# Sorting the picks by expert: rows gathered and transposed once, read by every expert as a window of 128 columns

**Trace summary.** How to read it: one execution, slowest core, us unless ns; L and a number is a source line. 1 busy time by engine, 2 the same in 40 slices (tenths; PEclk the granted TensorE clock), 3 DMA queues, 4 the chain that set the end, 5 groups by cost and what they waited for, 6 DMA issues and landing times.

```text
span 708.1 us, 13349 instructions
## 1 busy us (share of the span) xinstructions
PE 679.2 (96%) x4892; PEld 624.5 (88%) x4892; DVE 572.1 (81%) x817; ACT 402.6 (57%) x542; POOL 274.5 (39%) x233
## 2 busy tenths in 40 slices
PE   8999999998999989989999999999999999988995
PEld 5999999998989889648999999999999999966884
DVE  5599999986684753658888898888898988967785
ACT  6331322344541222477888888888888888752222
POOL 1151397789247220023433434444344544210101
PEclk9999999999999999999999999999999999998999
DMA  9551421320056281716899989999999999674211
GB/s 290 190 149 56 141 75 60 99 81 12 1 183 223 93 277 64 282 45 247 321 344 329 350 336 369 343 352 385 389 363 383 377 354 371 237 284 171 75 60 59
DMA packets 51438, 156.14 MB, mean 221 GB/s; under 512 B 8842, under 2 KB 30538, under 8 KB 38331
## 3 DMA queue, kind: packets, MB, share of 16 engines
q1 hardware_dynamic: 35905, 133.97, 52.2%
q10 hardware_dynamic: 9346, 12.13, 5.1%
q0 software_dynamic: 6144, 9.45, 3.9%
HBM read 149.83 MB, written 17.59 MB: 236 GB/s over the span
## 4 chain that ended last, share of the span: by engine, by line
PE 76%; DVE 8%; issue 5%; POOL 4%; DMA 3%; ACT 2%; ACTq 0%; POOLq 0%; SPq 0%; DVEq 0%
PE bank L564 70%; PE bank L568 7%; DMA out<-front 2%; DVE front L1636 1%; POOL uext L2140 1%; DVE front L1637 1%; DVE z L1326 1%; DMA uext<-expert_rows 1%; DVE front L1663 1%; POOL z L2227 1%; POOL grs L2220 1%; POOL uext L2139 1%; ACT front L2050 1%; DVE z L1471 1%; DVE scratch L1129 1%
## 5 line engine op out<-in xcount | busy, mean ns | idle before, releaser
L564 PE MATMUL bank<-ring_parts,hT_high 128*128 128x256 f32 (+1 forms) x1260 | 184.5, 289 | 0.1
L564 PEld LDWEIGHTS bank<-ring_parts,hT_high 128*128 128x128 f32 x1260 | 165.4, 189 | 4.1 <-DVE ring_parts L1229 0.3
L1359 DVE TENSOR_TENSOR ring_parts<-ring,catT_parts 128x2048 fp32r<-128x2048 f32 x64 | 146.0, 2282 | 1.0 <-ACT catT_parts L1897 1.0
L564 PE MATMUL bank<-catT_parts,hT_high 128*128 128x256 f32 (+1 forms) x1042 | 140.3, 285 | 1.7 <-DVE hT_high L1518 0.8
L564 PEld LDWEIGHTS bank<-catT_parts,hT_high 128*128 128x128 f32 x1042 | 128.9, 189 | 2.9 <-DVE hT_high L1518 1.0
L1897 ACT ACTIVATE catT_parts<-ring 128x2048 fp32r<-128x2048 f32 x64 | 123.3, 1926 | 6.7 <-PE bank L564 4.6
L1504 DVE TENSOR_TENSOR ring_parts<-ring,down_high 128x2048 fp32r<-128x2048 f32 x31 | 71.1, 2294 | 24.3 <-ACT down_high L1987 24.3
L1198 DVE SCALAR_TENSOR_TENSOR bank<-uext,cpar,bank 128x512 f32<-128x512 f32 x116 | 86.8, 748 | 0.0
L2283 POOL DMA_INDIRECT expert_rows<-front,cur_code x32 | 31.9, 996 | 130.7 <-issue 111.0
L2120 POOL TENSOR_TENSOR ring_parts<-ring,ring_parts 128x2048 fp32r<-128x2048 f32 x11 | 51.7, 4702 | 58.8 <-ACT ring_parts L1712 58.8
L564 PE MATMUL bank<-down_high,cv_parts 128*128 128x512 f32 x248 | 65.1, 404 | 0.0
(11 more groups left out here) (310 smaller groups left out, 1174.0 us busy)
## 6 DMA issues: line engine op xcount, KB each, us to landing
ring<-in_w_expert_gate SPq DMA_DIRECT2D x32, 1024.0 KB, 7.1
ring<-in_w_expert_up SPq DMA_DIRECT2D x32, 1024.0 KB, 7.9
ring<-in_w_expert_down SPq DMA_DIRECT2D x32, 1024.0 KB, 6.2
ring<-in_w_in SPq DMA_DIRECT2D x12, 1024.0 KB, 7.1
ring<-in_w_out SPq DMA_DIRECT2D x4, 1024.0 KB, 5.0
ring<-in_w_ple_gate SPq DMA_DIRECT2D x4, 1024.0 KB, 9.6
catT<-in_x_prompt SPq DMA_DIRECT2D x4, 512.0 KB, 5.0
z<-in_x_prompt SPq DMA_DIRECT2D x4, 512.0 KB, 6.1
```

Of the source, the lines that this page charges most:

```text
L564: return nc.tensor.matmul(out, lhsT, rhs, start=start, stop=stop, skip_group_check=True)
L1359: V.tensor_tensor(ring_r[:, 3 * par + m, :], ring[:, 3 * par + m, :], cat_r[:, m * CHUNK:(m + 1) * CHUNK].bitcast(F32), ALU.subtract).then ...
```

**Timings so far.**

- median of 3 runs: 708.82 us (708.76 to 712.45)
- span of the profiled execution: 708.1 us
- TensorE busy: 679.2 us (96%), granted clock full in the loop
- VectorE busy: 572.1 us (81%)
- ScalarE busy: 402.6 us (57%)
- GpSimd busy: 274.5 us (39%)
- moved by DMA: 156.14 MB, of it 9.45 MB by GpSimd's indirect DMAs
- chain that ended last: TensorE 76%, VectorE 8%, issue 5%, GpSimd 4%, DMA 3%, ScalarE 2%

**Computes.**

```python
def hier_moe(h, rg_w, rg_b, re_w, re_b, w_gate, w_up, w_down):
    t = h.reshape(n * l, d)
    g_prob = softmax(t @ rg_w + rg_b); g_top, g_idx = top_k(g_prob, 1)
    e_logit = the 8 logits of that group out of t @ re_w + re_b
    e_top, e_idx = top_k(softmax(e_logit), 2); e_top = e_top / sum(e_top)
    combine = one_hot(g_idx * 8 + e_idx) * g_top * e_top      # (tokens, 32 experts)
    hid = silu(einsum('td,edf->tef', t, w_gate)) * einsum('td,edf->tef', t, w_up)   # f = 256
    return einsum('tef,efd->td', hid * combine, w_down)

x = x + token_mix(rmsnorm(x))        # convolution heads and retention heads
x = x + hier_moe(rmsnorm(x))
x = x + rmsnorm(p @ w_ple) * sigmoid(x @ w_ple_gate)
y = rmsnorm(x)                       # at the end
```

**Modification.** The picks are ranked over all experts at once: `begin` is the running sum of the experts' counts, so that expert e holds the places `begin[e]` to `begin[e] + count[e]` of one sorted list of 1,152. Nine gathers of 128 rows bring this list, each is transposed once, and all of it stays in SBUF as `order_T`, 8 x 1,152 columns. An expert then reads 128 columns of it from `begin[e]` on, an address that ScalarE and VectorE each load into a register; the columns behind its own picks belong to the next experts and their results are not scattered. The old table of codes is still made, behind the first gathers, for the scatters. The down product of expert 0, like that of expert 31 before, runs as one plain fp32 product (4 matmuls) without the split of its weights.

```diff
 # the index tables (VectorE)
+            then(V.tensor_tensor_scan(upto, zero32, rp[:, TT, :], 0.0, ALU.add, ALU.add))
+            then(V.tensor_tensor(begin, upto, rp[:, TT, :], ALU.subtract))
+            V.tensor_copy(ovinfo[:, NOV + 1 + NE:], begin[0:1, :])
+            then(V.tensor_tensor(place_of, rp[:, 0:TT, :], bc(begin, 1, TT), ALU.add))
+            then(V.tensor_tensor(prod, M, bc(place_of, 1, 2), ALU.mult))
+            then(V.tensor_reduce(spot, prod, AX.X, ALU.add))
...
+            slots()              # the old table, now behind the sorted one
 # the gathers (GpSimd)
-            def gather(i, q):
-                wait(S["xt_ps"], NX * i + q - (NX - 1))
-                column(cur_tok[:, q:q + 1], tokidx, NX * i + q, S["cur_done"], NX * (i - 1) + q + 1)
...
+            def gather(t):
+                G.indirect_dma_start(X[t % len(X)], None, h2_d, bass.IndirectOffsetOnAxis(ap=sorted_tok[:, t:t + 1], axis=0),
+                                     bounds_check=T - 1, oob_is_err=False).then_inc(gathered[t % len(X)], 16)
...
+            for t in range(NT):
+                if t == 2:
+                    pool.wait_ge(S["ple_done"], TT)
+                if t >= len(X):
+                    pool.wait_ge(S["xt_ps"], t - len(X) + 1)
+                gather(t)
...
             with pool.Fori(1, LOOPS - 1) as i:
                 for q in range(NX):
-                    gather(i + 1, q)
                     scatter(i, q)
 # TensorE
-            def step(i, q, first=False, last=False):
+            def step(i, q):
                 gate_up(i, q)
-                if not last:
-                    x_T(*after(i, q))
-                if not first:
-                    down(*before(i, q))
+                (down_plain if plain(*before(i, q)) else down)(*before(i, q))
                 hid_T(i, q)
-            idle_products(14, 7)
+            idle_products(14, 4)
...
-            x_T(0, 0)
-            step(0, 0, first=True)
+            sorted_T(0)
+            gate_up(0, 0, (0,))
+            table(slotone, blockone, NBLK, 4)
+            for t in range(1, 4):
+                sorted_T(t)
+            gate_up(0, 0, (1,))
+            for t in range(4, NT):
+                sorted_T(t)
+            hid_T(0, 0)
 # the operands of the next expert: address, high part (ScalarE), low part (VectorE)
+        def window(begin_):
+            n = (KT - 1) * WIDE // P
+            return order_T[:, bass.ds(begin_, (n + 1) * P)].rearrange("p (b s) -> p b s", s=P)[:, 0:n + 1:WIDE // P, :]
+            def window_begin(i, q):
+                return act.value_load(ovinfo[0:1, bass.ds(NX * i + q + NOV + 1 + NE, 1)], min_val=0, max_val=WIDE)
+            def x_out(i, q, begin_):
+                A.activation(XT_hi[q % 2], window(begin_), ACT.Copy).then_inc(S["xt_sb"], 2)
-                for a in range(2):
-                    m = V.tensor_tensor(XT_lo[:, par, 4 * a:4 * a + 4, :],
-                                        bank[2 + a][:, :].rearrange("p (k s) -> p k s", k=4),
-                                        XT_hi[:, par, 4 * a:4 * a + 4, :].bitcast(F32), ALU.subtract)
-                m.then_inc(S["hlo_sb"], 1)
+                V.tensor_tensor(XT_lo[par], window(begin_), XT_hi[par].bitcast(F32), ALU.subtract).then_inc(S["hlo_sb"], 1)
 # ScalarE, one step: the next expert's high part moves ahead of the second weight part
                 if not last:
                     w_high_part(*after(i, q), 0)
+                    begin_ = window_begin(*after(i, q))
                 silu(i, q)
                 if not last:
+                    x_out(*after(i, q), begin_)
                     w_high_part(*after(i, q), 1)
-                    x_out(*after(i, q))
```

More of the change, by code:

```diff
@@ L50 @@
 EVEN = 1.5 * 2.0 ** 30
+NT = 2 * T // P
+WIDE = 2 * T
 NOV = (2 * T - NE) // SLOTS if SLOTS < 128 else 8
@@ L63 @@
                   ("decay_s", NH * NS), ("zeta_s", NH), ("eye8", NB * NB), ("row8", NB), ("rope", TT * 2 * 64),
-                  ("lane", P), ("block", NBLK), ("expert", NE), ("code", 2 * TT), ("back", NE), ("rev", NEG), ("ovj", NOV)):
+                  ("lane", P), ("block", NBLK), ("expert", NE), ("code", 2 * TT), ("sorted", NT), ("back", NE), ("rev", NEG), ("ovj", NOV)):
     COLS[_name] = (_at, _n)
@@ L111, in constants @@
     put("code", code)
+    put("sorted", np.broadcast_to(P * np.arange(NT)[None].astype(float), (P, NT)))
     put("back", np.broadcast_to((NE - 1 - np.arange(NE))[None].astype(float), (P, NE)))
@@ L151, in build @@
         one_hots = place("one_hots", [P, 2 * KT * T], BF16)
+        order_T = place("sorted_columns", [P, KT * WIDE + P], F32)
         hT = sb("hT", [P, KT, T])
@@ L168, in build @@
         x2_lo = place("x2T_low_parts", [P, 2, KT, P])
+        xt_low0 = place("xT_low_even", [P, KT, P])
         kz = sb("kz", [P, 512])
@@ L171, in build @@
         ple_w = place("ple_weights", [P, CHUNK], F32)
+        xt_odd = place("xT_odd", [P, 2, KT, P])
         qTs = sb("qTs", [P, NH, P])
@@ L264, in build @@
         even32 = kept(NE)
-        pick_e, pick_r, pick_w, deep, flag, posb, back_lane = (
[L266 to L270, removed]
+        tabz = kept(NBLK)
+        laneone = one_hots[:, 4 * D:4 * D + 2 * TT * P].bitcast(F16).rearrange("p (a n) -> p a n", a=2 * TT)
+        sortone = one_hots[:, 4 * D + 2 * TT * P:4 * D + 2 * TT * (P + NT)].bitcast(F16).rearrange(
+            "p (a n) -> p a n", a=2 * TT)
+        M = spent(2 * TT * NE).rearrange("p (k i n) -> p k i n", k=2, i=TT)
+        prod2 = spent(2 * TT * NE).rearrange("p (k i n) -> p k i n", k=2, i=TT)
+        pick_e, pick_r, pick_w, deep, flag, posb, back_lane = (
+            spent(2 * TT).rearrange("p (k i) -> p k i", k=2) for _ in range(7))
+        blockeq = spent(2 * TT * NBLK).rearrange("p (a n) -> p a n", a=2 * TT)
+        slotone = spent(TT * P).bitcast(F16).rearrange("p (a n) -> p a n", a=2 * TT)
+        blockone = spent(TT * NBLK).bitcast(F16).rearrange("p (a n) -> p a n", a=2 * TT)
         ovt = flat_h[:, 0:2 * NOV * NE].rearrange("p (a j e) -> p a j e", a=2, j=NOV)
         ovf = flat_h[:, 2 * NOV * NE:2 * NOV * NE + NOV + 1]
-        blockeq = work(2 * TT * NBLK).rearrange("p (a n) -> p a n", a=2 * TT)
-        assert rt[0] <= 2 * D and rl[0] <= CT * T, (rt[0], rl[0])
-        assert 4 * D + 2 * TT * (P + NBLK) <= 2 * KT * T
+        assert rt[0] <= 2 * D and rl[0] <= CT * T and rs[0] <= spent_end, (rt[0], rl[0], rs[0], spent_end)
+        assert 4 * D + 2 * TT * (P + NT) <= 2 * KT * T and KT * WIDE + P <= KT * T + TT * D
         junk = view(front, 4 * D, (D,))
-        X = [xn[:, 0, :], xn[:, 1, :], front[:, 2 * D:3 * D], front[:, 3 * D:4 * D]]
+        X = [xn[:, 0, :], xn[:, 1, :], flat_u[:, 0:D], flat_u[:, D:2 * D], ple_w[:, 0:D], ple_w[:, D:2 * D]]
+        X_over = front[:, 2 * D:3 * D]
         XT = flat_h[:, 0:2 * D].rearrange("p (a k s) -> p a k s", a=2, k=KT)
@@ L281, in build @@
         cat_lo = cat_r[:, 0:KT * T].rearrange("p (k t) -> p k t", k=KT)
-        flat_hi = h_hi[:, :, :].rearrange("p k t -> p (k t)")
-        XT_hi, XT_lo = (flat_hi[:, n * 2 * D:(n + 1) * 2 * D].rearrange("p (a k s) -> p a k s", a=2, k=KT) for n in range(2))
+        XT_hi = [cat_r[:, 4 * D:5 * D].rearrange("p (k s) -> p k s", k=KT), xt_odd[:, 0, :, :]]
+        XT_lo = [xt_low0[:, :, :], xt_odd[:, 1, :, :]]
         hid = view(cv, 0, (2, FF))
@@ L288, in build @@
                             for n in range(2))
-        yout = view(front, 0, (2, D))
+        yout = view(scratch, 0, (2, D))
         yin = flat_u[:, 0:2 * D].rearrange("p (a n) -> p a n", a=2)
@@ L327, in build @@
         y_stored = [sem(f"y_stored{i}") for i in range(2)]
-        gathered = [sem(f"gathered{i}") for i in range(NX)]
+        gathered = [sem(f"gathered{i}") for i in range(len(X))]
         scattered = [sem(f"scattered{i}") for i in range(2)]
@@ L335, in before, with plain, split_downs, sorted_block @@
             return (i, q - 1) if q else (i - 1, NX - 1)
+        def plain(i, q):
+            return isinstance(i, int) and (i, q) in ((0, 0), (LOOPS - 1, NX - 1))
+        def split_downs(i, q):
+            return NX * i + q
+        def sorted_block(t, a):
+            return order_T[:, 4 * a * WIDE:4 * (a + 1) * WIDE].rearrange("p (k s) -> p k s", k=4)[:, :, t * P:(t + 1) * P]
+        def window(begin_):
+            n = (KT - 1) * WIDE // P
+            return order_T[:, bass.ds(begin_, (n + 1) * P)].rearrange("p (b s) -> p b s", s=P)[:, 0:n + 1:WIDE // P, :]
+        def sorted_banks(t):
+            return pair(2 if t % 2 == 0 else 6)
         def after(i, q):
@@ L911, in _, with table, sorted_T, gate_up @@
             ple_tile(3)
[L913 to L917, removed]
-            ple_tile(4)
-            def x_T(i, q):
-                pe.wait_ge(gathered[q], 16 * i + 16)
+            def table(lanes, blocks, n_blocks, ready):
+                pe.wait_ge(S["one_hot"], ready)
+                for n in range(2 * TT):
+                    r = rows(n % TT)
```

(129 more changed lines are left out.)

150 lines of the change are left out of this document (80 added, 70 removed).

**Estimate beforehand.** With TensorE's transposes gone from the loop, VectorE and the DMA engines were taken to hold a step at 9.0 us. The sum was 708.8 + 7 (entry) - 18.6 (thirty steps) = 697 us, range 687 to 708.

**Outcome.** Change in run time: -2.5%.

The changed kernel takes 693.03 us (median of 4 runs, 689.66 to 696.04) where the kernel before took 710.63 us (708.76 to 712.95, 4 runs): ratio 0.975, 95% interval 0.970 to 0.980, some 18 us faster. The profiled execution took 691.82 us, its span is 690.0 us.

What follows compares the result with a forecast made beforehand.

Steps and rivals of the forecast that it cites:

- Thirty steps without 0.95 us of transposes, 28.5 us at most: Expert loop: eight transposes of the next expert's rows, some 0.95 us, leave each of thirty steps, saving 28.5 us at most.
- 9.0 us a step, since VectorE and the DMA engines would hold it there: Expert loop: a step falls from 9.62 us to 9.0 us, 18.6 us saved over thirty; DMA 8.6 to 9.2 us.
- VectorE near 8.5 us a step, with its register load hidden: Expert loop: VectorE falls from 8.66 to near 8.5 us a step, one subtraction of about 1.15 us replacing two of 686 ns.
- The slower end: Loop and entry: register loads cost 0.6 us a step, early gathers delay weights; nothing saved, 8 us paid, 717 us; slower 0.09.
- 7 us in front of expert 1, the time of 64 more transposes on TensorE: Before expert 1: eight more transpose groups 7.6 us, second table product under 1 us, one group moves away; +7 us.
- Gathers and evictions mostly hidden behind them: Before expert 1: the gathers and evictions of the sorted rows mostly hide behind the added transposes, within the +7 us.
- The plain down product of expert 0 about equals the split one: Expert 0: its plain down product takes about as long as the split one; no time added for it.
- The sum: Whole kernel: 708.8 + 7 - 18.6 = 697 us.

**Why the prediction was right, and where its terms were off.**

**The main cause.** The change made the kernel faster, 710.6 to 693.0 us, because it took two loads out of the loop: eight transposes a step on TensorE, which was never idle and set the pace, and one gather a step, whose cost on the DMA engines had been hidden behind the transposes. With the transposes alone put back into the changed kernel, a step took 9.64 us instead of 8.79 us and the kernel 716.9 us: without that part there is no gain. With the transposes alone taken out of the old kernel it took 700.0 us, and its later steps 9.57 us, because the weights came late beside the gathers (ScalarE waited 17.6 us for up weights between 435 and 590 us). With transposes and gathers both out of the old kernel a step took 8.75 us and the kernel 682.6 us, 29 us less. The change gets 18 of these 29 us. Most of the other 10.4 us (693.0 - 682.6) is the price of bringing in, transposing and copying all sorted rows before the second expert: expert 1 begins at 337.25 us in the changed kernel and at 328.29 us with both parts left out.

**Thirty steps without 0.95 us of transposes, 28.5 us at most.** Right in its mechanism, and a little high: TensorE had no idle time in the loop, and without the transposes most early steps of the old kernel took 8.69 us instead of 9.61 us, 0.92 us less. A single transpose shows as 276 ns in the groups by line, but eight lengthen a step by 0.9 us only. The Trainium skill's page "TensorE: Matmul & The Clock Gate", section "Part 4: PE-mode transpose", gives about 275 ns for one in a kernel, in bf16; the trace has the same length for these fp32 ones, and it is the pace, not the length, that the loop paid.

**9.0 us a step, since VectorE and the DMA engines would hold it there.** This term was mis-sized: 8.79 us were measured, 0.83 us saved a step and not 0.62 us, or 24.8 us and not 18.6 us. In this trace neither of the two held the steps: nearly all took 8.73 to 8.77 us, and TensorE waited once between experts 1 and 31, 0.70 us for VectorE, so its own work still set the pace. The forecast took 3.36 MB a step at 365 to 389 GB/s. The trace after has 377 GB/s, or 3.31 MB in 8.79 us: a little less to carry at a better rate than in the loop before (365 GB/s), where the DMA share had already been 0.98. So that share did not say how much room was left. That the DMA engines come next with the gathers still in the loop, the old kernel without its transposes shows, at 9.57 us in the later steps. The Trainium skill's page "DMA: Bandwidth & Descriptors", section "Where 436 GB/s comes from", gives about 358 GB/s as the limit of one core at HBM, half of what its stack gives to two, and says that it binds between HBM and SBUF; by that no step could be shorter than 3.31 MB / 358 GB/s = 9.2 us, an estimate by that page. The traces of this kernel do not agree: 377 GB/s from 400 to 580 us and 379 GB/s from 435 to 590 us after the change, and the measurement decides.

**VectorE near 8.5 us a step, with its register load hidden.** Right: it is busy 174.97 of 180 us, which is 8.5 us of 8.79 us, the new subtraction took 1,216 ns where 1.15 us had been taken, and no row of the loop shows a wait for a register. The slower end, register loads holding up VectorE and ScalarE and weights late for experts 2 and 3, did not come.

**7 us in front of expert 1, the time of 64 more transposes on TensorE.** The transposes were sized rightly; the entry cost more. Expert 1's first product came 11.2 us later than before: 8.2 us in the stretch from expert 0's first product on (16.6 against 8.4 us), 2.9 us before it. In that stretch TensorE waits 0.56 us only; the 64 transposes take 7.8 us where 7.6 us had been taken, the second table 0.65 us, and one group of about 1 us is gone. What the forecast lacked there is a slow start: the first 24 products take 4.48 us, the next 24 only 2.94 us, at a granted clock of 0.66 from 320 to 325 us and of 1.00 from there to 330 us. The 2.9 us had been put at nothing, and not all of them need be the change's: that start moves by some 2 us between runs. The old kernel with transposes or gathers of later experts left out began expert 0 at 319.7 and 319.9 us instead of 317.7 us, the changed one with work added to its loop at 318.8 and 319.1 us instead of 320.6 us.

That the transposes fill this stretch does not mean that it ends earlier without them. With those 64 left out the kernel took 692.7 us, since TensorE then waited 7.55 us for the ninth gather; with their gathers left out too it took 691.6 us, since TensorE waited 3.80 us for copies and its products then ran slower. TensorE's transposes, the landing of the ninth gather and the copies of the blocks by ScalarE and VectorE, in fixed order between the work for experts 0 and 1, end within a few us of each other, and taking away one or two shows the next. "Gathers and evictions mostly hidden behind them" was true only in that sense. What the copies alone would give back was not tried.

**The plain down product of expert 0 about equals the split one.** Not quite: it takes 3.43 us of TensorE (343.06 to 346.49 us), a split one in the loop 2.8 us. The 0.6 us lie in the thirty steps.

**The sum.** 697 us was forecast with 7 us lost and 18.6 us saved; the profiled executions have 11.2 us lost and 24.8 us saved. Both terms were too small, by 4 and 6 us, and it was luck that these misses nearly cancelled: -13.6 us where -11.6 us had been forecast. The other 4.5 us of the 18.1 us between the two spans lie behind the loop (93.4 us from expert 31's first product to the end before, 88.9 us after) and had no term. About 2 us of these are transposes and products early in the layer's last part: 7.8 us before (640.3 to 648.1 us, granted clock 0.67 from 640 to 650 us) and 5.7 us after (626.0 to 631.7 us, 1.00 from 626 to 636 us). The rest was not taken apart.

**What to carry to other kernels.**

In a loop where one engine is never idle, taking work off it pays only down to the next limit, and that limit is found by leaving out the loads in turn and together: here about 11 us for the transposes alone, 29 us for both, and nothing for the gathers alone, since with the transposes put back a step took 9.64 us against 9.62 us. Work that is done once in front of a loop instead of piecewise within it has to be priced as a chain through all engines that it crosses, here DMA, TensorE and two copying engines, since each of them can set the end of it. An experiment that puts a load back should put back its buffers as well, or it measures a new wait.

**What the runs showed of the hardware.**

From 435 to 590 us the DMA share was 0.99 in the old kernel without its transposes, where ScalarE waited 17.6 us for up weights, and 0.99 in the changed kernel, where it waited for none, at 374 and 379 GB/s. The landing time told them apart: 1 MB of up weights landed 9.8 us after issue in the first and 6.2 us in the second, and 5.7 us in the old kernel without gathers too (share 0.97, 374 GB/s).

In front of the changed loop TensorE waited 2.52 us for the first gather, where the kernel before waited 1.71 us, and behind it its granted clock was 0.83 between 320 and 330 us instead of 1.00: the first groups of eight products took 1.83 and 1.91 us, later ones 1.12 us, so these ran mostly at 1.2 GHz and not at 2.4 GHz. With eight sorted blocks left out the mean of that window was 0.66. TensorE was then idle for 3.80 us up to 334.84 us, and the next 16 products took 3.76 us instead of 2.17 us: the shorter entry was paid back in slower products.
